# Loading and multiplying the first third of an adaptation matrix by rows, with the small vectors on a second DMA queue

### What is the reference?

```python
mod = (jax.nn.silu(c) @ w_ada + b_ada)[:, None, :]      # w_ada: 1024 x 6144
shift1, scale1, gate1, shift2, scale2, gate2 = jnp.split(mod, 6, axis=-1)
h    = rms_norm(x, norm1_g) * (1 + scale1) + shift1     # x: 256 x 1024
proj = h @ w_in                                         # w_in: 1024 x 5376
...                                                     # two token mixers, gates, w_out
x    = x + gate1 * mixed
h2   = rms_norm(x, norm2_g) * (1 + scale2) + shift2
x    = x + gate2 * moe_ffn(h2, ...)                     # 32 experts, three 1024 x 1024 matrices each
return rms_norm(x, normf_g)
```

### Which lines change?

The first four units hold 256 rows each of columns 0 to 2047 (runs of 8 KB) and bring both shift and scale. TensorE multiplies each unit when it has landed, 32 matmuls of the profile in each, and accumulates shift and scale in two banks over all four. The transposes of x come after unit 2 and use other banks, the turned result goes to bank 1, the first projection tile waits for hT slice by slice, and five matmuls instead of eight keep the array busy before it. ScalarE's queue issues the small vectors and the first biases.

```diff
--- before.py
+++ after.py
@@ -55,7 +55,7 @@
 NVEC = sum(n for _, n in VECS)
 
 
-LOADS = [("ada", 512 * c, 512) for c in range(4)]
+LOADS = [("ada0", T * c, 2 * D) for c in range(4)]
 LOADS += [("lora", 3 * W, 256), ("k", W, 512), ("r", 0, 512), ("v", 2 * W, 512), ("q", 1792, 512), ("km", 2304, 512), ("vm", 2816, 512)]
 for _i, (_kind, _c) in enumerate((("ga", 3328), ("ga", 3840), ("gb", 4352), ("gb", 4864))):
     LOADS += [(_kind, _c, 512)] + [("ada", 2048 + 1024 * _i + 512 * _j, 512) for _j in range(2)]
@@ -78,6 +78,7 @@
 TILES += [("yb", U_WB, 128 * m, m) for m in range(KC)]
 
 AT_CHUNK = (32, 39)
+XT_BANKS = (2, 3, 0, 6)
 for _c, _i in enumerate(AT_CHUNK):
     TILES.insert(_i + 1, ("R", None, 0, _c))
 AFTER_CHUNKS = AT_CHUNK[1] + 7
@@ -340,7 +341,7 @@
             def wait_multiplied(u):
 
                 if u < 4:
-                    sp.wait_ge(sem["mod_done"], u // 2 + 1)
+                    sp.wait_ge(sem["mod_done"], u + 1)
                 elif u < U_WA:
                     last = [i for i, (kind, n, _, _) in enumerate(TILES) if u in ((n, n + 1) if kind == "mod" else (n,))][-1]
                     sp.wait_ge(sem["tile_done"], last + 1)
@@ -354,29 +355,19 @@
                     wait_multiplied(u - 4)
                 kind, c0, w = LOADS[u]
                 name = dict(ada="w_ada", wa="w_branch_a", wb="w_branch_b", out="w_out").get(kind, "w_in")
-                src = A[name][c0:c0 + 512, :] if w == D else A[name][:, c0:c0 + w]
+                if kind == "ada0":
+                    src = A["w_ada"][c0:c0 + T, 0:w]
+                else:
+                    src = A[name][c0:c0 + 512, :] if w == D else A[name][:, c0:c0 + w]
                 k = src.shape[0] // P
                 sp.dma_start(unit(u)[:, 0:k * w].rearrange("p (k n) -> p k n", k=k),
                              src.rearrange("(k p) n -> p k n", p=P)).then_inc(unit_full[u % 4], 16)
 
             load_unit(0)
-            row = 0
-            for name, n in VECS:
-                src = A[name]
-                if name == "c":
-                    src = src[0]
-                elif name == "rwkv_r_k":
-                    src = src.rearrange("h n -> (h n)")
-                sp.dma_start(colrows[row:row + n, :], src.rearrange("(a b) -> a b", b=P)).then_inc(sem["vecs_loaded"], 16)
-                row += n
             load_unit(1)
             sp.dma_start(x3[:, :, :], A["x"][0].rearrange("(a p) d -> p a d", p=P)).then_inc(sem["x_loaded"], 16)
             load_unit(2)
             load_unit(3)
-            bias = A["b_ada"].rearrange("(v g n) -> g v n", v=6, g=4)
-            for g in range(4):
-                sp.dma_start(bada0[32 * g:32 * g + 32, :].rearrange("p (v n) -> p v n", v=2),
-                             bias[g:g + 1, 0:2, :].broadcast_to([32, 2, 256])).then_inc(sem["bada_loaded"], 16)
             load_unit(4)
             load_unit(5)
             sp.dma_start(w2[0:64], A["rwkv_w2"]).then_inc(sem["lora_loaded"], 16)
@@ -384,6 +375,7 @@
             sp.dma_start(g2, A["rwkv_g2"]).then_inc(sem["lora_loaded"], 16)
             sp.dma_start(rw, A["router_w"].rearrange("(p k) e -> p k e", p=P)).then_inc(sem["router_loaded"], 16)
             sp.dma_start(rbias, A["router_b"].rearrange("(a e) -> a e", a=1).broadcast_to([P, NE])).then_inc(sem["router_loaded"], 16)
+            bias = A["b_ada"].rearrange("(v g n) -> g v n", v=6, g=4)
             for g in range(4):
                 sp.dma_start(modrest[32 * g:32 * g + 32, :, :], bias[g:g + 1, 2:6, :].broadcast_to([32, 4, 256])).then_inc(sem["bada_rest_loaded"], 16)
             for u in range(6, N_UNITS):
@@ -559,6 +551,19 @@
                 ins.then_inc(sem["act_chain"], 1)
                 act.wait_ge(sem["act_chain"], n[0])
 
+            row = 0
+            for name, n_cols in VECS:
+                src = A[name]
+                if name == "c":
+                    src = src[0]
+                elif name == "rwkv_r_k":
+                    src = src.rearrange("h n -> (h n)")
+                act.dma_start(colrows[row:row + n_cols, :], src.rearrange("(a b) -> a b", b=P)).then_inc(sem["vecs_loaded"], 16)
+                row += n_cols
+            bias = A["b_ada"].rearrange("(v g n) -> g v n", v=6, g=4)
+            for g in range(4):
+                act.dma_start(bada0[32 * g:32 * g + 32, :].rearrange("p (v n) -> p v n", v=2),
+                              bias[g:g + 1, 0:2, :].broadcast_to([32, 2, 256])).then_inc(sem["bada_loaded"], 16)
             act.wait_ge(sem["cols_ready"], 1)
             nc.scalar.activation(sigc, col("c", 0, 8), ACT.Sigmoid).then_inc(sem["sigc_ready"], 1)
             act.wait_ge(sem["ss_ready"], 1)
@@ -568,7 +573,7 @@
             act.wait_ge(sem["modcols_read"], 1)
             for k in range(4, KC):
                 act.wait_ge(sem["xT_done"], k // 2 + 1)
-                nc.scalar.activation(hT[:, k, :], PS[:, 2 + k // 2, (k % 2) * T:(k % 2) * T + T], ACT.Identity,
+                nc.scalar.activation(hT[:, k, :], PS[:, XT_BANKS[k // 2], (k % 2) * T:(k % 2) * T + T], ACT.Identity,
                                      bias=sh1c[:, k:k + 1], scale=s1c[:, k:k + 1]).then_inc(sem["hT_act"], 1)
 
             def read_tiles(a, b):
@@ -777,10 +782,10 @@
                 V.tensor_scalar(xn[:, a, :], x3[:, a, :], rstd[:, a:a + 1], None, ALU.mult).then_inc(sem["xn_ready"], 1)
             dve.wait_ge(sem["bada_loaded"], 64)
             for v in range(2):
-                dve.wait_ge(sem["mod_done"], v + 1)
+                dve.wait_ge(sem["mod_done"], 4)
                 V.tensor_tensor(modrow[:, T * v:T * v + T], PS[:, 1 + 6 * v, 0:T], bada0[:, T * v:T * v + T], ALU.add).then_inc(sem["modrow_ready"], 1)
             dve.wait_ge(sem["modcols_done"], 1)
-            turned = PS[:, 6, :].rearrange("p (v j g r) -> p v g j r", v=2, j=2, r=32)
+            turned = PS[:, 1, :].rearrange("p (v j g r) -> p v g j r", v=2, j=2, r=32)
             V.tensor_copy(sh1c.rearrange("p (g j) -> p g j", j=2), turned[:, 0, :, :, 0])
             V.scalar_tensor_tensor(out=s1c.rearrange("p (g j) -> p g j", j=2), in0=turned[:, 1, :, :, 0], scalar=1.0,
                                    in1=col("norm1_g", 0, 8).rearrange("p (g j) -> p g j", j=2),
@@ -788,7 +793,7 @@
             dve.wait_ge(sem["modcols_read"], 1)
             for k in range(4):
                 dve.wait_ge(sem["xT_done"], k // 2 + 1)
-                V.tensor_scalar(hT[:, k, :], PS[:, 2 + k // 2, (k % 2) * T:(k % 2) * T + T], s1c[:, k:k + 1],
+                V.tensor_scalar(hT[:, k, :], PS[:, XT_BANKS[k // 2], (k % 2) * T:(k % 2) * T + T], s1c[:, k:k + 1],
                                 sh1c[:, k:k + 1], ALU.mult, ALU.add).then_inc(sem["hT_dve"], 1)
 
             def shift(j0, nj, signal=None):
@@ -1202,28 +1207,35 @@
                 return last
 
             pe.wait_ge(sem["scr_ready"], 1)
-            for v in range(2):
-                modulate(2 * v, 1 + 6 * v, 0).then_inc(sem["mod_done"], 1)
-                for b in range(4 if v == 0 else 0):
+            for u in range(4):
+                full(u)
+                w = unit(u).rearrange("p (k n) -> p k n", k=2)
+                for j in range(2):
+                    for v in range(2):
+                        for g in range(4):
+                            c0 = D * v + T * g
+                            last = M.matmul(PS[32 * g:32 * g + 32, 1 + 6 * v, 0:T], scr[:, 2 * u + j, :], w[:, j, c0:c0 + T],
+                                            start=(u == j == 0), stop=(u == 3 and j == 1), tile_position=(0, 32 * g))
+                last.then_inc(sem["mod_done"], 1)
+                if u != 2:
+                    continue
+                for b in range(4):
                     for k in (2 * b, 2 * b + 1):
                         for a in range(TT):
                             pe.wait_ge(sem["xn_ready"], a + 1)
                             c0 = (k % 2) * T + a * P
-                            last = M.transpose(PS[:, 2 + b, c0:c0 + P], xn[:, a, P * k:P * k + P], ident)
+                            last = M.transpose(PS[:, XT_BANKS[b], c0:c0 + P], xn[:, a, P * k:P * k + P], ident)
                     last.then_inc(sem["xT_done"], 1)
 
             for j in range(4):
                 pe.wait_ge(sem["modrow_ready"], j // 2 + 1)
-                last = M.transpose(PS[:, 6, P * j:P * j + P], modrow[:, P * j:P * j + P], ident)
+                last = M.transpose(PS[:, 1, P * j:P * j + P], modrow[:, P * j:P * j + P], ident)
             last.then_inc(sem["modcols_done"], 1)
-            keep_warm(8, 7)
+            keep_warm(5, 7)
 
             def tile(i, part=(0, KC)):
 
                 kind, n, c0, j = TILES[i]
-                if i == 0:
-                    pe.wait_ge(sem["hT_dve"], 4)
-                    pe.wait_ge(sem["hT_act"], 4)
                 if i >= 4 and part[0] == 0:
                     before = TILES[i - 4][0]
                     if before in BY_VECTOR:
@@ -1248,6 +1260,8 @@
```

(2 more changed lines are left out.)

### What did one profiled run look like?

The page is one execution under the profiler, slowest core; times in us unless marked ns, Lnnn a source line. Parts: engine busy times, 40 slices in busy tenths (PEclk is TensorE's granted clock), DMA queues, the critical chain, the costliest instruction groups (busy, mean ns, idle before and its releaser), DMA issues.

```text
span 1297.6 us, 18880 instructions
## 1 busy us (share of the span) xinstructions
PE 1199.6 (92%) x8213; PEld 674.1 (52%) x8213; DVE 338.1 (26%) x615; ACT 145.1 (11%) x263; POOL 55.8 (4%) x121
## 2 busy tenths in 40 slices
PE   3999999999999999998989898969999999999896
PEld 2887668777545544454444343435444455443432
DVE  1263533438521212121111111111222122121112
ACT  0241310012110010000000000000000000000002
POOL 5000120111000000000000000000000000000000
PEclk9999999999999999999999999999999999999998
DMA  9934353549869999999999999999999999999994
GB/s 340 325 116 173 115 210 132 196 166 376 359 270 426 427 425 426 423 424 425 425 426 426 426 426 425 425 422 423 407 425 424 425 426 425 427 424 426 425 425 171
DMA packets 65702, 467.43 MB, mean 360 GB/s; under 512 B 4230, under 2 KB 6208, under 8 KB 32836
## 3 DMA queue, kind: packets, MB, share of 16 engines
q1 hardware_dynamic: 64324, 461.83, 86.8%
q0 software_dynamic: 1280, 4.21, 1.1%
HBM read 464.96 MB, written 1.06 MB: 359 GB/s over the span
## 4 chain that ended last, share of the span: by engine, by line
PE 70%; DMA 24%; DVE 2%; ACT 2%; issue 1%; SPq 0%; POOL 0%; DVEq 0%; POOLq 0%
PE PS L1550 24%; DMA ring<-in_exp_w_up 22%; PE PS L1602 13%; PE PS L1255 11%; PE PS L1523 5%; PE PS L1531 3%; PE PS L1475 2%; DMA ring<-in_w_ada 2%; PE PS L1402 1%; PE PS L1595 1%; PE PS L1200 1%; PE PS L1252 1%; PE PS L1462 1%; ACT PR_t L694 1%; PE PS L1391 1%
## 5 line engine op out<-in xcount | busy, mean ns | idle before, releaser
L1550 PE MATMUL PS<-ring,GAB_t 128*64 128x256 f32 (+1 forms) x2720 | 435.2, 467 | 29.9 <-DMA ring<-in_exp_w_up 25.3
L1550 PEld LDWEIGHTS PS<-ring,GAB_t 128*64 128x64 f32 x2720 | 200.9, 138 | 230.4 <-issue 147.2
L1602 PE MATMUL PS<-ring,PR_t 128*64 128x512 f32 x848 | 192.1, 594 | 11.9 <-ACT PR_t L694 11.9
L1255 PE MATMUL PS<-hT_t,ring 128*128 128x256 f32 x608 | 137.9, 383 | 0.6 <-DVE hT_t L791 0.6
L1255 PEld LDWEIGHTS PS<-hT_t,ring 128*128 128x128 f32 x608 | 113.4, 190 | 18.8 <-issue 2.5
L1602 PEld LDWEIGHTS PS<-ring,PR_t 128*64 128x64 f32 x848 | 62.1, 136 | 107.0 <-issue 100.8
L1118 DVE TENSOR_SCALAR PR_t<-PS 128x256 f32<-128x256 f32 x64 | 27.2, 425 | 242.6 <-PE PS L1552 242.6
L1109 DVE TENSOR_SCALAR PR_t<-PS 128x512 f32<-128x512 f32 x32 | 22.1, 692 | 251.3 <-PE PS L1552 251.3
L1046 DVE TENSOR_TENSOR PR_t<-PS,GAB_t 64x512 f32<-64x512 f32 x32 | 21.9, 684 | 208.9 <-PE PS L1602 208.9
L1523 PEld LDWEIGHTS PS<-QK_t,hT_t 128*128 128x128 f32 x512 | 59.8, 195 | 19.3 <-issue 18.8
L1523 PE MATMUL PS<-QK_t,hT_t 128*128 128x128 f32 x512 | 63.0, 282 | 6.7 <-issue 6.4
(11 more groups left out here) (309 smaller groups left out, 830.1 us busy)
## 6 DMA issues: line engine op xcount, KB each, us to landing
ring<-in_exp_w_gate SPq DMA_DIRECT2D x64, 2048.0 KB, 32.6
ring<-in_exp_w_down SPq DMA_DIRECT2D x53, 2048.0 KB, 31.6
ring<-in_exp_w_up SPq DMA_DIRECT2D x53, 2048.0 KB, 31.4
ring<-in_w_ada SPq DMA_DIRECT2D x12, 2048.0 KB, 9.0
extra_half<-in_exp_w_up SPq DMA_DIRECT2D x11, 2048.0 KB, 35.6
extra_half<-in_exp_w_down SPq DMA_DIRECT2D x11, 2048.0 KB, 27.1
ring<-in_w_in SPq DMA_DIRECT2D x10, 2048.0 KB, 14.4
ring<-in_w_out SPq DMA_DIRECT2D x2, 2048.0 KB, 11.4
```

The lines of the kernel that those rows point to most:

```text
L1255: last = M.matmul(PS[:, 4 + i % 4, 0:T], w[:, k, c0:c0 + P], x[:, k, :], start=(k == 0), stop=(k == k_all - 1))
L1550: last = M.matmul(o, x[:, s, :], quarters(chunk(mat, s))[:, js, h, :], start=(s == 0), stop=False, tile_position=(0, 64 * h))
L1602: last = M.matmul(PS[64 * h:64 * h + 64, 3, :], hidT[:, q, 64 * f:64 * f + 64], chunk(mat, 4 * (q // 2) + 2 * f + q % 2)[:, 512 * h:512 * ...
```

### How fast was the old version?

| | before |
|---|---|
| median of 3 runs | 1299.77 us (1298.74 to 1300.13) |
| the profiled execution's own time | 1299.34 us |
| span in the profile | 1297.6 us |
| TensorE busy | 1199.6 us, 92% of the span |
| VectorE, ScalarE, GpSimd busy | 338.1, 145.1 and 55.8 us |
| moved by DMA | 467.43 MB, mean 360 GB/s |
| chain that ended last | PE 70%, DMA 24%, DVE 2%, ACT 2%, issue 1% |

### What did the forecast say?

Ahead of the first projection tile, TensorE was taken to wait only for the matrix's landing and multiplication. Gains of 3.1, 1 and 3 us, less 1 us, gave about 6 us: 1293.8 us, between 1289.5 and 1297.2.

### Faster or slower?

About level: a run takes 0.4% less time than it did.

| | before | after |
|---|---|---|
| median | 1299.87 us (1298.74 to 1300.13, 6 runs) | 1295.26 us (1294.24 to 1296.24, 6 runs) |
| the profiled execution's own time | 1299.34 us | 1294.95 us |
| span in the profile | 1297.6 us | 1293.2 us |
| TensorE busy | 1199.6 us | 1200.1 us |
| chain that ended last | PE 70%, DMA 24% | PE 73%, DMA 22% |

The ratio is 0.996, 95% interval 0.995 to 0.9971: 4.6 us faster.

A forecast was written before the change was run, and what follows sets the result against it.

The forecast's parts named there:

- The path: From the first projection tile on, TensorE is busy and releases the expert loads, so gains before it arrive nearly whole.
- The burst: Matmuls behind the matrix's last landing: only the last unit's 32 of 128 remain, 3.1 us instead of 6.2, gain 3.1 us.
- The clock: First projection tiles may meet the low clock, after short bursts with idle between and fewer warming matmuls: 1 us off.
- The landing: Adaptation matrix transfers: 8 KB runs at 410 to 425 GB/s bring about 10 MB in 2 to 4 us earlier, gain 3 us.
- The slices of hT: First projection waits for hT slice by slice: about 1.4 us less, 0.4 us goes to adding bias halves, gain 1 us.
- The small vectors: Issued on ScalarE's queue, they cost little, since the first unit lands after them; no size given.

### Why was the prediction right in the sum and wrong in its parts?

The main cause of the outcome (1299.87 to 1295.26 us, ratio 0.996, interval 0.995 to 0.9971) is that the matmuls which can run only after the last piece of the matrix has landed took 1.98 us instead of 6.22 us. With x transposed first and all four pieces multiplied after the last landing that burst took 7.15 us, and the time was 1301.03 us beside 1296.08 us of the changed kernel: the whole gain was gone. The next loads start later there too, but between the first tile and 368 us that kernel loses no more of its lead than the changed one, 0.59 and 0.55 us.

- **The path.** The prediction said that what is won before the first projection tile reaches the end nearly whole, because TensorE is busy from there on and frees the buffers of the expert loads. That held through the prologue and into the expert stage: a lead of 5.71 us at the first tile was still 5.17 us at 582 us, and in a second profile of the same kernel 6.93 us became 6.74. In the expert stage executions differ by several microseconds; these two led by 4.56 and 2.77 us in the last expert pair, and the medians of all runs lie 4.6 and 4.2 us below the kernel before.
- **The burst: the right mechanism, mis-sized.** The prediction took half of the matmuls out at an unchanged pace, 6.2 to 3.1 us. Measured: 6.22 to 1.98 us, a gain of 4.2 instead of 3.1. In the kernel before, the burst ran at a granted clock averaging 0.59, that is largely at 1.2 GHz, after TensorE had idled 4.5 us; this was priced as if it were the matmuls' own pace. With that stretch filled by idle matmuls, the same 64 in the same order took 3.66 us instead of 6.18. So about 2.5 us of the 4.2 is the clock, and 1.7 us the halved work at the full clock (with two pieces multiplied behind the landing, the 64 matmuls took 3.69 us). Counted the other way round, halving at the low clock gives the forecast 3.1 us and the clock the 1.1 us that the forecast lacked. The Trainium skill, TensorE: Matmul & The Clock Gate, section What's actually happening, says that TensorE's clock runs at 1.2 GHz when the engine has been idle and at 2.4 GHz when it has been busy. The trace agrees with these two levels in direction: 97 ns for each matmul at the low clock and 57 ns at the full one.
- **The clock: the wrong sign.** The prediction took 1 us off, because bursts with idle between them might bring the first tiles to the low clock. They did not: the first tile took 3.73 us from its first matmul to its eviction in both kernels. The low clock did return between bursts, off the path: the third piece's 32 matmuls took 3.39 us in one profile and 1.93 us in the other. Before the last burst the transposes of x, 1.97 us of them, end 0.9 us ahead of it, and the clock was 1.00 there. That they are what holds it was not tried by a run that leaves them elsewhere; it fits the kernel before with its idle stretch filled, where the burst ran at the full clock too. So the change won time on the clock, where the prediction charged for it.
- **The landing: the step that failed.** The prediction had the last unit land 3 us sooner, through 8 KB runs at 410 to 425 GB/s. It landed at 29.11 us in one profile and at 27.88 us in another, against 29.53 before: 0.4 to 1.65 us. The rate was estimated well: in steady flow, between 18 and 25 us, it rose from 386 to 422 GB/s. The time taken from it was not: 10 MB take 25.3 us at 396 GB/s and 23.5 to 24.4 us at 410 to 425, which is 0.9 to 1.7 us less, and not 2 to 4. The rest would have had to come from the start and from the last stretch. There the rate rose as well, from 303 to 376 GB/s, but in the first profile the 0.8 MB above the 9.7 MB that the landing needs went to the next loads. With the rows moved in 2 KB runs again the last unit landed at 29.91 us and the time was 1296.58 us, a ratio of 0.9963 where the changed kernel had 0.996 and 0.9961: nearly all of the gain is there without the longer runs.
- **The slices of hT: right.** 1 us was forecast; from the end of the burst to the first tile it took 3.29 us before and 2.34 after, 0.95 us less. This is read from the profiles; no run took it out alone, nor the five warming matmuls instead of eight.
- **The small vectors: no cost at the end, for another reason.** The prediction let them arrive before the first unit. They did not, and had not done so in the kernel before: the first unit landed at 8.5 us (8.7 before) and the vectors at 12.19 us (10.45 before). So the first multiplication waited for them, not for its unit, until 13.63 us. It cost nothing, as TensorE idled again before the third unit. With vectors and biases back on SyncE the time was 1296.42 us, and its ratio (0.9955 to 0.9983) can't be told from the changed kernel's.

The forecast sum, 6 us, came near the lead of 5.71 us at the first tile because errors offset each other, which is luck: the landing was forecast 1.4 to 2.6 us too well, the burst and the clock 1.1 and 1 us too badly.

### What carries over to other kernels?

When a product must wait for a large load, cut the load along the summed dimension: each piece is then multiplied when it lands, and only the last piece's share stands behind the last landing. When pricing a burst from a profile, look at its granted clock and at the idle stretch ahead of it: a burst behind a wait may run at half clock, and there keeping the engine busy can be worth as much as taking work out (2.5 us for the pace and 1.7 us for the halved work here). Compare small gains ahead of a long transfer-bound stage by a mark before that stage as well as by the time.

### What did the runs show of the hardware that was not expected?

- The windows give a granted clock of 1.00 from the start, but the first 64 matmuls by w_ada took 6.47 us in the kernel before and 6.35 us after, 100 ns each, against 57 ns later. Their pace is that of the lower clock. In other profiles the same 64 took 4.91 to 6.38 us, so there some of them ran faster. Before the first change of the clock in a trace, the column did not tell it.
- Rows of 8 KB moved at 420 to 431 GB/s between 18 and 25 us in five profiles, runs of 2 KB at 386 to 389 GB/s in three.
- Small vectors and biases, 0.29 MB, did not change the total by being on a second queue: from 5 to 15 us the rate was 383 GB/s with them there and 381 GB/s with them on SyncE's queue. The Trainium skill, DMA: Bandwidth & Descriptors, section Queues, rings and completion order, says that the queues of SyncE and ScalarE run on the same 16 DMA engines, which take turns between them. By that, a second queue adds no engine, and the trace agrees in that the sum of the rates did not rise. The vectors landed at 12.02 to 12.24 us on the second queue beside 8 KB runs, at 9.44 us beside 2 KB runs, and at 10.10 to 10.68 us on SyncE's queue (four profiles, one and three).
- Whether an idle stretch brings the low clock differed between two executions of the same kernel: 32 matmuls took 1.93 us after 3.57 us of idling in one, 3.39 us after 2.98 us in the other.
- The last of the same loads landed at 27.88 and 29.11 us in two executions of the same kernel. A mechanism that is to explain a microsecond of landing needs more than one profile of each kernel.
